# Sliding-window attention in a decoder trunk: bfloat16 probabilities and transposes, products with V in two column groups, normalisation one step later

**Trace summary.** The page is one execution under the profiler, slowest core; times in us unless marked ns, Lnnn a source line. Parts: engine busy times, 40 slices in busy tenths (PEclk is TensorE's granted clock), DMA queues, the critical chain, the costliest instruction groups (busy, mean ns, idle before and its releaser), DMA issues.

```text
span 3018.6 us, 53805 instructions; the slowest of 8 cores (3003.7 to 3018.6 us)
## 1 busy us (share of the span) xinstructions
PE 2814.2 (93%) x18176; PEld 1548.8 (51%) x18176; DVE 1746.7 (58%) x4240; ACT 980.5 (32%) x2742; POOL 151.5 (5%) x286
## 2 busy tenths in 40 slices
PE   2899999998999999999889999999989999999898
PEld 2755555554446555555544655555544555454443
DVE  1146666665773466666667446666667445556667
ACT  1123333333431333333333233333333233333320
POOL 0000000000000000000000000000000000000000
PEclk8899999999999999999999999999999999999999
DMA  6243332334334433333253344444343444444342
GB/s 169 68 73 50 63 57 50 63 51 92 133 128 93 75 64 58 62 62 60 42 168 135 89 80 71 71 66 69 64 140 128 102 80 77 71 71 78 79 146 101
DMA packets 60379, 256.21 MB, mean 85 GB/s; under 512 B 6992, under 2 KB 12560, under 8 KB 47616
## 3 DMA queue, kind: packets, MB, share of 16 engines
q0 software_dynamic: 43680, 145.18, 28.9%
q1 hardware_dynamic: 14976, 101.10, 9.2%
q10 hardware_dynamic: 1456, 6.49, 0.7%
HBM read 356.19 MB, written 45.78 MB: 133 GB/s over the span
## 4 chain that ended last, share of the span: by engine, by line
PE 75%; DVE 14%; issue 5%; ACT 3%; DMA 3%; DVEq 1%; ACTq 0%; POOLq 0%
PE ps L449 45%; PE ps L558 18%; PE ps L505 3%; PE ps L674 3%; ACT sb_Sp L729 2%; DVE sb_Sp L896 2%; PE ps L493 2%; DVE sb_negm L901 2%; PE ps L520 2%; DVE sb_scr L1048 1%; DMA sb_bufB<-xin 1%; DVE sb_scr L1052 1%; ACT sb_scr L800 1%; DVE sb_Sp L907 1%; PE ps L472 1%
## 5 line engine op out<-in xcount | busy, mean ns | idle before, releaser
L449 PE MATMUL ps<-sb_bufA,sb_wbuf 128*128 128x512 bf16 (+5 forms) x4864 | 916.5, 346 | 16.4 <-DVE sb_bufB L1030 16.4
L449 PE MATMUL ps<-sb_bufB,sb_wbuf 128*128 128x512 bf16 (+5 forms) x4864 | 842.1, 328 | 23.6 <-DVE sb_bufA L1030 23.6
L449 PEld LDWEIGHTS ps<-sb_bufA,sb_wbuf 128*128 128x128 bf16 x4864 | 433.8, 98 | 449.2 <-issue 26.6
L449 PEld LDWEIGHTS ps<-sb_bufB,sb_wbuf 128*128 128x128 bf16 x4864 | 408.2, 98 | 420.9 <-issue 36.3
L729 ACT ACTIVATE sb_Sp<-sb_Sp,sb_negm 128x257 f32<-128x257 f32 x608 | 304.6, 503 | 866.6 <-DVE sb_negm L901 866.6
L904 DVE RECIPROCAL sb_rden<-sb_den 128x2 f32<-128x2 f32 x304 | 50.5, 166 | 393.5 <-ACT sb_Sp L729 393.5
L896 DVE SCALAR_TENSOR_TENSOR sb_Sp<-sb_dm,ps 128x256 f32<-128x256 bf16 x608 | 229.2, 419 | 55.0 <-PE ps L493 46.1
L558 PE MATMUL ps<-sb_wres,sb_bufB 128*128 128x512 bf16 (+1 forms) x1056 | 247.5, 385 | 9.3 <-DVE sb_bufB L1087 4.8
L737 ACT CAST sb_PTsb<-ps 128x512 bf16<-128x512 f32 x304 | 175.7, 578 | 213.3 <-PE ps L505 211.6
L1104 POOL DMA_DIRECT2D sb_wbuf<-win x208 | 110.3, 531 | 2550.7 <-PE ps L449 1731.2
L558 PE MATMUL ps<-sb_wres,sb_bufA 128*128 128x512 bf16 (+1 forms) x960 | 228.8, 390 | 7.9 <-ACT sb_bufB L858 4.4
(11 more groups left out here) (157 smaller groups left out, 2359.3 us busy)
## 6 DMA issues: line engine op xcount, KB each, us to landing
sb_wbuf<-win POOLq DMA_DIRECT2D x208, 512.0 KB, 5.3
sb_wres<-wout POOLq DMA_DIRECT2D x48, 512.0 KB, 7.6
xres<-sb_bufA SPq DMA_DIRECT2D x20, 1024.0 KB, 3.9
sb_bufB<-xres SPq DMA_DIRECT2D x18, 1024.0 KB, 4.9
sb_bufA<-xin SPq DMA_DIRECT2D x11, 1024.0 KB, 5.0
xres<-sb_bufB SPq DMA_DIRECT2D x10, 1024.0 KB, 3.9
sb_bufA<-xres SPq DMA_DIRECT2D x9, 1024.0 KB, 4.8
y<-sb_bufB SPq DMA_DIRECT2D x8, 1024.0 KB, 3.9
```

Source lines behind the costliest of these rows:

```text
L449: ins = h.matmul(ps[bank][:, 0:n], lhsT=w[:, kc, :], rhs=hcols(l, kc, s, n), start=(kc == 0), stop=(kc == 15))
```

**Starting point.**

| what | before |
| --- | --- |
| median of 3 runs | 3021.92 us (3020.84 to 3183.14) |
| profiled execution: its time, its span | 3020.14 us, 3018.6 us |
| TensorE matmuls (PE) busy | 2814.2 us, 93% |
| VectorE (DVE) busy | 1746.7 us, 58% |
| ScalarE (ACT) busy | 980.5 us, 32% |
| mean granted TensorE clock, core 0 | 0.978 |
| transposes of the probabilities (L505), busy | 183.6 us, 1216 matmuls |
| products with V (L520), busy | 117.5 us, 1216 matmuls |
| VectorE idle ahead of the reciprocal (L904), waiting for the exponential | 393.5 us |
| gating after the products (L916), mean of one | 286 to 287 ns, 608 of them |

**Computes.**

```python
def sink_attention(q, k, v, dist, mask, sinks):
    scale = HEAD_DIM ** -0.5
    s = jnp.einsum('...qkgd,...skd->...kgqs', q, k, preferred_element_type=jnp.float32) * scale
    slopes = alibi_slopes().reshape(N_KV_HEADS, GQA_GROUP, 1, 1)
    s = jnp.where(mask, s - slopes * dist.astype(jnp.float32), NEG_INF)
    sink = sinks.astype(jnp.float32).reshape(N_KV_HEADS, GQA_GROUP, 1, 1)
    m = jnp.maximum(s.max(-1, keepdims=True), sink)
    p = jnp.exp(s - m)
    denom = p.sum(-1, keepdims=True) + jnp.exp(sink - m)
    p = (p / denom).astype(v.dtype)
    return jnp.einsum('...kgqs,...skd->...qkgd', p, v)
...
o_att, k_buf, v_buf = sink_attention(...)   # window of 128, blocks of 128 queries against 256 keys
mix = jnp.concatenate([o_att * jax.nn.silu(g_att), o_conv * jax.nn.silu(g_conv)], axis=-1)
out = jnp.einsum('btm,md->btd', mix, w_out)
return layer_norm(DEEPNORM_ALPHA * x + out, ln_g, ln_b)
```

**Patch.** The exponentials stay in float32, now in two buffers instead of three. The normalised probabilities are written to new bfloat16 buffers `Pb`, and are transposed as bfloat16 into a bfloat16 view of the same PSUM bank. On VectorE, the reciprocal and the two multiplications of step i are issued after the bias and the maximum of step i+1. The products with V use 64 columns of V for each head and write the two heads to partitions 0 to 63 and 64 to 127 of one 128x128 area, in place of two areas of which half was used; so the gating is one operation on 128 partitions in place of two on 64. The semaphore counts follow.

```diff
-        Spf = [sb("Sp%d" % i, [128, 536], F32) for i in range(3)]
+        Spf = [sb("Sp%d" % i, [128, 514], F32) for i in range(2)]
+        Pb = [sb("Pb%d" % i, [128, 2, 256], BF16) for i in range(2)]
...
                     elif kind == "T":
+                        e.wait_ge("const_dve", 2)
                         e.wait_ge("p_done", 2 * gs + 2)
                         e.wait_ge("pt_sbuf", gs)
                         e.wait_ge("s_pt", 8 * l)
                         for ee in range(2):
                             for sc in range(2):
-                                ins = h.transpose(out=ps[6][:, (ee * 2 + sc) * 128:(ee * 2 + sc + 1) * 128],
-                                                  in_=Sp[i % 3][:, ee, sc * 128:(sc + 1) * 128], identity=idf[:, :])
+                                ins = h.transpose(out=ps6h[:, (ee * 2 + sc) * 128:(ee * 2 + sc + 1) * 128],
+                                                  in_=Pb[i % 2][:, ee, sc * 128:(sc + 1) * 128], identity=identb[:, :])
...
-                        e.wait_ge("gated", 2 * (gs - 2) + 2 if i >= 2 else 2 * steps0)
+                        e.wait_ge("gated", gs - 1 if i >= 2 else steps0)
-                        for ee in range(2):
-                            for sc in range(2):
-                                ins = h.matmul(ps[OB[r]][:, ee * 128:(ee + 1) * 128],
-                                               lhsT=vv[:, bi - 1 + sc, kc2 * 128:(kc2 + 1) * 128],
+                        for sc in range(2):
+                            for ee in range(2):
+                                f0 = kc2 * 128 + ee * 64
+                                ins = h.matmul(ps[OB[r]][ee * 64:(ee + 1) * 64, 0:128],
+                                               lhsT=vv[:, bi - 1 + sc, f0:f0 + 64],
                                                rhs=PTsb[r][:, ee, sc, :], start=(sc == 0), stop=(sc == 1))
...
ScalarE, S:
-                        r = i % 3
+                        r = i % 2
-                        e.wait_ge("exp_done", 2 * (gs - 3) + 2 if i >= 3 else 2 * steps0)
-                        e.wait_ge("pt_psum", gs - 2 if gs >= 3 else 0)
+                        e.wait_ge("p_done", 2 * (gs - 2) + 2 if gs >= 2 else 0)
ScalarE, T:
-                               in_=ps[6][:, :].rearrange("p (e s q) -> p e s q", e=2, s=2)).then_inc(sems["pt_sbuf"], 1)
+                               in_=ps6h[:, 0:512].rearrange("p (e s q) -> p e s q", e=2, s=2)).then_inc(sems["pt_sbuf"], 1)
...
VectorE:
+                def normalise(i):
+                    gs = steps0 + i
+                    r = i % 2
+                    e.wait_ge("exp_done", 2 * gs + 2)
+                    h.reciprocal(out=st_rden[r][:, :], in_=st_den[r][:, :]).then_inc(sems["recip"], 1)
+                    e.wait_ge("recip", gs + 1)
+                    e.wait_ge("pt_psum", gs - 1 if gs >= 2 else 0)
+                    for ee in range(2):
+                        h.tensor_scalar(out=Pb[r][:, ee, :], in0=Sp[r][:, ee, 0:256],
+                                        scalar1=st_rden[r][:, ee:ee + 1], scalar2=None,
+                                        op0=ALU.mult).then_inc(sems["p_done"], 1)
VectorE, S:
-                        e.wait_ge("pt_psum", gs - 2 if gs >= 3 else 0)
+                        e.wait_ge("p_done", 2 * (gs - 2) + 2 if gs >= 2 else 0)
...
-                        e.wait_ge("exp_done", 2 * gs + 2)
-                        h.reciprocal(out=st_rden[r][:, :], in_=st_den[r][:, :]).then_inc(sems["recip"], 1)
-                        e.wait_ge("recip", gs + 1)
-                        for ee in range(2):
-                            h.tensor_scalar(out=Sp[r][:, ee, 0:256], in0=Sp[r][:, ee, 0:256],
-                                            scalar1=st_rden[r][:, ee:ee + 1], scalar2=None,
-                                            op0=ALU.mult).then_inc(sems["p_done"], 1)
+                        if i >= 1:
+                            normalise(i - 1)
+                        if i == 8 * (NPB - 1 - l) - 1:
+                            normalise(i)
VectorE, PV:
-                        for ee in range(2):
-                            h.scalar_tensor_tensor(
-                                out=mcols(l, c, bi * 128, 128, ee * 64, (ee + 1) * 64),
-                                in0=ps[OB[i % 2]][ee * 64:(ee + 1) * 64, ee * 128:(ee + 1) * 128], scalar=0.5,
-                                in1=mcols(l, c, bi * 128, 128, ee * 64, (ee + 1) * 64),
-                                op0=ALU.mult, op1=ALU.mult).then_inc(sems["gated"], 1)
+                        h.scalar_tensor_tensor(out=mcols(l, c, bi * 128, 128), in0=ps[OB[i % 2]][:, 0:128], scalar=0.5,
+                                               in1=mcols(l, c, bi * 128, 128),
+                                               op0=ALU.mult, op1=ALU.mult).then_inc(sems["gated"], 1)
```

More of the change, by code:

```diff
@@ L543, in _ @@
                                 p = min(p for p, (s, n) in enumerate(full) if c_lo + nrow <= s + n)
-                                e.wait_ge("gated", 2 * (steps0 + 7 * per_c + k + 1))
+                                e.wait_ge("gated", steps0 + 7 * per_c + k + 1)
                                 e.wait_ge("conv_mixed", mixed(l, 7, p))
@@ L574, in _ @@
                             elif k == 0:
-                                e.wait_ge("gated", 2 * first_step(lz + 1))
+                                e.wait_ge("gated", first_step(lz + 1))
                             else:
@@ L603, in _ @@
                         e.wait_ge("qs_done", 16 * (l + 1))
-                        e.wait_ge("gated", 2 * first_step(l + 1))
+                        e.wait_ge("gated", first_step(l + 1))
                         e.wait_ge("s_biased", 2 * sg if bb >= 1 else 0)
```

**Forecast.** The prediction took TensorE, busy for 93% of the span, to bound the kernel. Transposes 40 us, products with V 20 us and returned waits 38 us sum to 98 us less, so 2924 us, range 2875 to 2970.

**Effect.** Faster: a run takes 3.3% less time than it did.

The changed kernel takes 2920.3 us against 3021.9 us: a ratio of 0.9667, interval 0.965 to 0.9683, or 102 us less. The profiled execution took 2920.75 us, its slowest core 2919.2 us.

What follows compares the result with a forecast made beforehand.

Steps and rivals of the forecast that it cites:

- 60 us for the step: TensorE's attention step between projections, 0.97 us, 304 times: transposes to save 40 us in all, products with V 20 us.
- 38 us for VectorE: Half of TensorE's 75.8 us of waits for VectorE to come back, through later normalisation and joined gating.
- That TensorE bounds the kernel: TensorE busy for 93% of the span; the change counts through its time on attention steps and the waits they bring.
- TensorE's waits for the bias and for the bank of a gate projection: Before scores, 35.8 us for VectorE's bias operation; 40 us for its gate multiplication to free a bank; half expected back.
- the cautious 0.30 us: Four bfloat16 transposes in a step, taken from a range of 0.25 to 0.32 us, against 0.43 us in float32.
- narrower products: Four products with V in each step, weights half as wide, same 128 moving columns: 0.25 instead of 0.32 us.
- the two score products, in two row groups: Scores in each step: 0.22 us for 512 columns in all, with no sign of running side by side.
- The later normalisation: On VectorE, normalising a step later fills the 393.5 us idle ahead of the reciprocal with the next step's bias and maximum.
- The feared loss: Later probabilities reach the transposes after TensorE: some 0.5 us wait in each of 304 steps, 152 us, leaving 3076 us.

**Why the prediction was right in its sum and wrong in its terms.**

The kernel was forecast at 2924 us with a range of 2875 to 2970 us, and took 2920.3 us. The main cause of the 102 us is that VectorE no longer holds up TensorE as much: with the normalisation one step later and one gating in place of two, but float32 transposes and so a step of TensorE as long as before (0.98 against 0.97 us), the kernel took 2956.8 us, 65 us less than before. The bfloat16 transposes, which shorten that step by 0.21 us, bring the other 36 us. The forecast had it the other way round, 60 us for the step and 38 us for VectorE. Its sum was right in part by luck: the step's saving reached the end only in part, and VectorE's relief was worth more than was counted.

Built up part by part, the normalisation moved one step later and nothing else gave 2986.8 us (35 us less than before); bfloat16 probabilities and transposes added, but with the old products, 2960.9 us (26 us less again); the products in column groups and the single gating as well, 2920.3 us (41 us less again). Taken out of the changed kernel one at a time, bfloat16 transposes are worth 36 us (2956.8 us without), products and gating together 41 us (2960.9 us), the later normalisation 37 us (2957.1 us, with a third buffer so that the edit makes no wait of its own). That sums to 114 us for a gain of 102 us, so the parts overlap little.

- That TensorE bounds the kernel, and that the time moves by its step and its waits, held. The step fell from 0.97 to 0.77 us, 61 us over 304 steps, where 60 us were forecast. TensorE's waits for the bias and for the bank of a gate projection, of which half was expected back, 38 us of 75.8 us, fell by 27 us, and all its waits from 190.7 to 158.5 us, 32 us. With the step as long as before, float32 transposes and all else of the change, they fell to 142.7 us, 48 us: so the shorter step gave back 16 us as waits.
- The transposes were forecast to save 0.13 us a step, 40 us. They were mis-sized. With the products of 128 columns behind them, four transposes take 0.22 us in bfloat16 against 0.44 us in float32: 0.22 us a step, 67 us of TensorE. The measured pitch of another bfloat16 transpose in the kernel, 0.063 us, which would have made 0.25 us, was a better guide than the cautious 0.30 us. Of what TensorE saved, 26 to 36 us reached the end. Putting the float32 transposes back into the changed kernel shows where the rest went: their 64 us of steps come with 16 us less of waits and 9 us less in the projections and the output projection, at a granted clock of 0.983 against 0.977 on the profiled cores. That leaves the 39 us between the two profiled executions. Why the clock differed was not settled.
- The step of the prediction that failed is that narrower products would take 0.25 in place of 0.32 us and so save 20 us of TensorE. They do take 0.23 us, but the step does not shrink: with 128 columns put back it was 0.76 us, against 0.77 us with 64. The 0.32 us was never the price of the products alone. Wide products take 0.22 us where the output projection, with weights of the same 128x128 form, follows them; the other 0.10 us is the change to the form of the scores (64 rows of weights). In the changed kernel the change of form comes one group earlier, between transposes and narrow products: the first weight load of the narrow products starts 0.11 us after the last transpose load has ended, and the transposes stretch from 0.22 to 0.32 us. That the step still fell by the forecast 0.20 us is luck: the transposes saved more than was forecast, and the products nothing.
- That the two score products, in two row groups, showed no sign of running side by side was rightly read across to the products: with the products ordered head by head the four took 0.24 us, in turns between the groups 0.23 us, and neither is below the 0.22 us of four wide ones.
- What this part of the change does bring comes from VectorE. With 128 columns and two gatings put back alone, the kernel took 2960.9 us, 41 us more, and its trace has the same step on TensorE, 110 us more work on VectorE, 26 us more waits of TensorE, and 11 us more in the projections. The joined gating is the difference there: it takes 285 ns for 128 partitions, about what each of the two took for 64 (286 to 287 ns). No run joined or split the gating without changing the products, so that the gating is the reason is read from that trace, not shown by a run of its own.
- The later normalisation was expected to win waits back, and did: VectorE's idle time for the exponential went from 393.5 to 1.7 us, for 35 to 37 us of the kernel's time. Together with the gating it was counted too low, 38 us of waits for both, where the two brought 65 us with TensorE's step unchanged. Most of those 393.5 us had cost nothing.
- The feared loss, transposes that wait some 0.5 us in every step for later probabilities, did not come: the changed kernel has 2.1 us of waits before the transposes, for the buffer behind them. A wait of the other kind is near, though: with the normalisation in its own step and two bfloat16 buffers, VectorE waited 350.5 us for the transposes, and the kernel took 3020.9 us. The two buffers of the change are enough only because it normalises a step later.

The Trainium skill, "TensorEngine Tiling (Array Packing)", section "Key Properties", says that changing the tiling mode drains TensorE. The trace agrees where the weights go from the full form to a smaller one: the change from transposes to column groups cost 0.09 to 0.10 us in every step, and that from wide products to the scores' row groups as much. A price for going from column groups to row groups does not show: the narrow products took 0.23 to 0.24 us whatever followed. The same page's "Theoretical Speedup" of up to 2x for 64 columns did not appear here: four products took 0.23 us, 0.24 us with neighbours in one group, and 0.22 us with 128 columns and no change of form behind them. The page "TensorE: Matmul & The Clock Gate" of the Trainium skill, section "Back-to-back issue gap", gives some 81 ns for a matmul of 128 columns in a stream of loads and matmuls. The measurement differs: with work of the same form behind them, four wide products took 0.22 us, some 55 ns each; the 80 ns each ahead of the scores hold the change of form.

**What to carry to other kernels.**

Where TensorE is nearly full and another engine feeds it in order, cut both: time saved on TensorE turns partly into waits (64 us of steps brought 36 us here), and work taken from VectorE is worth something even where TensorE is busy for 93% of the span. Judge a group of matmuls by the time from its start to the start of the work after it, and compare places where different work follows: a change of the weights' form is paid in the group ahead of it, and looks there like that group's own time. When terms of a forecast come out right one by one, still undo the parts one by one: here each pitch came out within 0.02 us of its forecast, and the reasons were others. When a producer is moved in an in-order list, work out anew which earlier step frees its buffer, since two buffers can be enough in one place and cost the whole gain in another.

**What the runs showed of the hardware that was not expected.**

A change from weights of 128x128 to weights of 64 rows or 64 columns cost 0.09 to 0.10 us and shows in the group ahead: bfloat16 transposes 0.32 instead of 0.22 us, float32 transposes 0.54 instead of 0.44 us, wide products 0.32 instead of 0.22 us. Without such a change behind them, four products with 128 columns of weights took 0.22 us and four with 64 columns 0.24 us, so half the width saved nothing. Two column groups gave no overlap in either order. Float32 transposes of 128x128 take 0.11 us each and bfloat16 ones 0.055 us, half. A VectorE operation on 128 partitions took 285 ns, as long as the same one on 64.
